# Visiting the experts of a mixture-of-experts layer group by group instead of one of each group in turn

## The diff under test

Place q now holds expert q itself: the loads take the experts in their natural order, and the selection writes `e2` in that order too.

```diff
             def load_gu(q, c):
-                e = q % NG * EPG + q // NG
+                e = q
                 sp.dma_start(gu[q % RING][:, 2 * c:2 * c + 2, :], w_gu[e, :, 2 * c:2 * c + 2, :]).then_inc(gu_loaded[q % RING][min(c, 2)], 16)

             def load_dn(q):
-                e = q % NG * EPG + q // NG
+                e = q
                 for c in range(2):
                     sp.dma_start(dn[q % RING][:, 2 * c:2 * c + 2, :], w_dn[e, :, 2 * c:2 * c + 2, :]).then_inc(dn_loaded[q % RING], 16)
...
                 for c in range(2):
-                    st.done(nv.scalar_tensor_tensor(e2[:, c, :].rearrange("p (e g) -> p g e", g=NG), g_b[:, c, :, None].to_broadcast([P, NG, EPG]), -FAR,
+                    st.done(nv.scalar_tensor_tensor(e2[:, c, :].rearrange("p (g e) -> p g e", g=NG), g_b[:, c, :, None].to_broadcast([P, NG, EPG]), -FAR,
                                                     E[:, c, :].rearrange("p (g e) -> p g e", g=NG), ALU.mult, ALU.add))
```

## The computation

```
def hierarchical_moe(h, w_route_group, b_route_group, w_route_expert, b_route_expert, w_gate_up, w_down):
    g_logits = (h @ w_route_group).astype(jnp.float32) + b_route_group
    g_idx = jnp.argmax(g_logits, axis=-1)
    ...
    e_logits = (h @ w_route_expert)...reshape(t_tok, N_GROUPS, EXPERTS_PER_GROUP) + b_route_expert
    e_logits = jnp.take_along_axis(e_logits, g_idx[:, None, None], axis=1)[:, 0]
    top_v, top_j = lax.top_k(e_logits, TOP_K)
    e_id = g_idx[:, None].astype(jnp.int32) * EXPERTS_PER_GROUP + top_j.astype(jnp.int32)
    return grouped_experts(h, e_id, e_w, w_gate_up, w_down)

# per expert e, for its rows xb:
    gu = xb @ w_gate_up[e]                                             # 1024 x 1024
    y = (jax.nn.silu(gu[:, :D_EXPERT]) * gu[:, D_EXPERT:]) @ w_down[e] # 512 x 1024
```

## Baseline

| | us |
|---|---|
| median of 3 runs (1187.14 to 1187.79) | 1187.19 |
| the profiled execution, its own time | 1183.84 |
| span of the profile | 1182.1 |
| TensorE (PE) busy | 1115.2 (94%) |
| VectorE busy | 494.3 (42%) |
| ScalarE busy | 216.6 (18%) |
| GpSimd busy | 356.1 (30%) |
| gate/up matmuls L1888, 7,168 | 410.9 |
| down matmuls L1898, 3,584 | 215.6 |

### Its profile

The page is one execution under the profiler, slowest core; times in us unless marked ns, Lnnn a source line. Parts: engine busy times, 40 slices in busy tenths (PEclk is TensorE's granted clock), DMA queues, the critical chain, the costliest instruction groups (busy, mean ns, idle before and its releaser), DMA issues.

```text
span 1182.1 us, 36565 instructions
## 1 busy us (share of the span) xinstructions
PE 1115.2 (94%) x14976; PEld 807.1 (68%) x14977; DVE 494.3 (42%) x1174; ACT 216.6 (18%) x480; POOL 356.1 (30%) x576
## 2 busy tenths in 40 slices
PE   7999999999999998899999999999999999999596
PEld 7889999998777775366766656566756666666342
DVE  3456355456999999611111111111111111111198
ACT  3331111122222221111111111111111111111333
POOL 0042321010000000244444444444444444444122
PEclk9999999999999998999999999999999999999798
DMA  9963311027322458999989379999699996499993
GB/s 314 321 181 122 126 56 37 19 72 227 112 107 107 169 188 316 413 363 412 413 322 411 109 285 413 414 377 413 238 415 415 373 413 265 188 413 412 396 347 149
DMA packets 105663, 320.43 MB, mean 271 GB/s; under 512 B 14536, under 2 KB 46424, under 8 KB 89220
## 3 DMA queue, kind: packets, MB, share of 16 engines
q1 hardware_dynamic: 91220, 288.08, 63.6%
q0 software_dynamic: 12512, 25.24, 5.9%
q10 hardware_dynamic: 1872, 6.29, 1.3%
HBM read 290.68 MB, written 33.62 MB: 274 GB/s over the span
## 4 chain that ended last, share of the span: by engine, by line
PE 73%; DVE 14%; issue 6%; DMA 4%; ACT 1%; SPq 1%; DVEq 0%; POOLq 0%; POOL 0%; ACTq 0%
PE bank L1888 33%; PE bank L1898 16%; PE bank L1547 4%; PE bank L1549 4%; PE bank L1548 4%; DVE h L1293 2%; PE bank L1534 2%; PE bank L1536 2%; PE bank L1535 2%; DVE h L1296 1%; PE bank L1594 1%; DMA sh2b<-mod_rows 1%; DVE gated L1497 1%; PE bank L1603 1%; DVE fin L1509 1%
## 5 line engine op out<-in xcount | busy, mean ns | idle before, releaser
L1888 PE MATMUL bank<-gu,xT 128*32 128x256 f32 x7168 | 410.9, 380 | 22.0 <-issue 21.1
L1888 PEld LDWEIGHTS bank<-gu,xT 128*32 128x32 f32 x7168 | 255.9, 110 | 161.4 <-issue 37.7
L1898 PE MATMUL bank<-dn,aT 128*32 128x256 f32 x3584 | 215.6, 379 | 0.5 <-DVE aT L1462 0.5
L1454 DVE STREAM_TRANSPOSE xT<-xg 128x256 f32<-128x256 f32 x113 | 50.3, 445 | 374.9 <-PE bank L1888 372.5
L1898 PEld LDWEIGHTS bank<-dn,aT 128*32 128x32 f32 x3584 | 129.6, 110 | 64.5 <-DVE aT L1462 1.0
L726 POOL DMA_INDIRECT xg<-h_rows,g_idx x116 | 121.2, 1045 | 99.4 <-POOL g_idx L723 98.4
L738 POOL DMA_INDIRECT y_rows<-y_sb,s_idx x112 | 114.7, 1024 | 112.6 <-POOL s_idx L734 98.2
L1547 PE MATMUL bank<-hT_h,win_h 128*128 128x256 f32 x384 | 110.0, 286 | 1.8 <-ACT z2T L849 1.1
L1548 PE MATMUL bank<-hT_l,win_h 128*128 128x256 f32 x384 | 107.2, 279 | 0.0
L1549 PE MATMUL bank<-hT_h,win_l 128*128 128x256 f32 x384 | 107.2, 279 | 0.0
L975 ACT ACTIVATE act_s<-bank 128x128 f32<-128x128 f32 x112 | 31.2, 278 | 374.9 <-PE bank L1888 374.9
(11 more groups left out here) (276 smaller groups left out, 1257.4 us busy)
## 6 DMA issues: line engine op xcount, KB each, us to landing
gu<-in_w_gate_up SPq DMA_DIRECT2D x128, 1024.0 KB
dn<-in_w_down SPq DMA_DIRECT2D x64, 1024.0 KB
y<-y_rows SPq DMA_DIRECT2D x24, 512.0 KB, 5.7
ada_raw<-in_w_ada SPq DMA_DIRECT2D x20, 512.0 KB, 8.1
ada_raw<-in_w_ada SPq DMA_DIRECT2D x10, 1024.0 KB, 5.9
win_raw<-in_w_in SPq DMA_DIRECT2D x8, 768.0 KB, 8.9
h_rows<-h SPq DMA_DIRECT2D x12, 512.0 KB, 2.7
fin<-x_rows SPq DMA_DIRECT2D x12, 512.0 KB, 12.9
```

Of the source, the lines that this page charges most:

```text
L1454: nv.transpose(xT[:], xg[:, u, :]).then_inc(S["xe_made"], 1)
L1888: last = mm(ps[2][g * RB:(g + 1) * RB, 0:2 * HQ], xT[:, k * RB:(k + 1) * RB], cols[:, g], start=k == 0, stop=k == KD - 1)
L1898: last = mm(ps[3][g * RB:(g + 1) * RB, 0:DQ], aT[:, k * RB:(k + 1) * RB], dn[s][:, k, g * DQ:(g + 1) * DQ], start=k == 0, stop=k == KE - 1)
```

## On the chip

The kernel now needs 2.7% more time.

The changed kernel took 1218.66 us (median of 4 runs, 1216.85 to 1222.93) against 1187.16 us for the kernel before: a ratio of 1.0272, 95% interval 1.0241 to 1.0302, or +31.5 us. The profiled execution took 1220.14 us, its span is 1218.4 us, 36.3 us more than that of the profile before.

What follows compares the result with a forecast made beforehand. The prediction took DMA transfers to bound the last 16 experts: from 886 us, 253.5 us of full queue put the first y tile near 1141 us against 1116.2 before, +25 us in all, giving 1211 us, range 1202 to 1220.

Steps and rivals of the forecast that it cites:

- The main cause: Last 16 experts: 38 blocks, about 209 us of TensorE against 262 us of transfers, so the DMA becomes the limit.
- The blocks per group, read from the distances of the load issues: Distances between load issues before the change give the four groups 31, 43, 19 and 19 blocks, 112 together.
- The start of the full stretch, load 18 near 886 us: In the weight loads: load 18 goes out near 886 us, and from there the DMA queue never empties.
- The bytes and the rate from there to the first y tile: From load 18 to the final stage's first y tile: 104.7 MB at 413 GB/s, 253.5 us.
- The path to the tile: Into the final stage: queued bytes alone set when the first y tile lands, near 1141 us against 1116.2 before.
- The final stage unchanged behind that tile: After the first y tile: the stage behind stays as before, so the sum is +25 us.
- The changed write of the selection: In the selection, which writes in the new order: its cost is negligible.
- The strongest way to not slower: Distances hide waits, small experts not at the end, DMA free before the last expert, tile's 5.66 us gone: 1181 us.

## Review

### Why the prediction was right

It was 1211 us, between 1202 and 1220, and slower; measured were 1218.66 us. The direction and the cause came as forecast; the size came out 7.7 us above the forecast and only 1.3 us below the end of the range. The forecast loss was 24 us, the measured one 31.5.

**The main cause.** The new order moves the limit of the last 16 experts from TensorE to the DMA. Groups 2 and 3 have 19 blocks each, against 31 and 43 in groups 0 and 1 (a block is up to 32 rows of one expert, 5.18 us of TensorE). Visited last, in one stretch, they need 38 blocks, 197 us, but 16 loads of weights, which follow each other every 16.6 us once the queue is full, 265 us; and the x1 rows, the constants and the first y tile of the final stage stand in the same queue behind them. In the trace after the change the DMA runs at 410 GB/s from 888 us until that tile lands at 1147.4 us (its share is 1.01; only for three us around 1139.5 it is between 0.84 and 0.96). The tile lands 31.2 us later than before; the medians differ by 31.5 us. With the changed order of blocks but the weights read in the order of before, the kernel took 1218.89 us, as slow as the change; with a small and a large group taking turns, 1179.34 us; with the changed order and half of the down weights in the last 16 loads, 1192.52 us.

**The blocks per group, read from the distances of the load issues: right.** Places count the experts from 0 in the order in which they are loaded. The weights of three experts fit at a time, and a load goes out when the expert three places before it is through, so the distance of two loads gives one expert's blocks. After the change the same counts appear in the new order. The loads of places 8, 9 and 10, for instance, go out 21.33, 21.43 and 12.08 us apart, which are the 4, 4 and 2 blocks of places 5 to 7, group 0's last three; read from the kernel before those had been 4, 4 and 2. This step carried the forecast: the profile's figures (the DMA at 271 GB/s over the span, with single slices up to 415) do not say which experts are small, nor that they would stand together.

**The start of the full stretch, load 18 near 886 us: right.** The prediction had the DMA busy without a break from the load of place 18 on. It went out at 887.86 us.

**The bytes and the rate from there to the first y tile: mis-sized by 6 us.** The prediction had 104.7 MB at 413 GB/s, 253.5 us, and the tile at 1141 us. The trace moved 106.28 MB at 410 GB/s in 259.4 us. The rows of the blocks were 7.47 MB and not 7, and the weights, x1 rows, constants and y tile 98.75 MB and not 97.5, the difference presumably parts of the later y tiles, which are issued together with the first: 1.6 MB in all, 3.8 us at 413 GB/s. The lower rate makes the other 2 us. The sum was also added up a little high: its terms as printed give 104.5 MB and not 104.7, and 886 + 253.5 is 1139.5 us and not 1141. Done exactly, it would have been some 2 us further off.

**The path to the tile: one wait was left out.** The prediction let the bytes in the queue alone set when the tile lands. In the trace the tile is issued only when the last block's rows have been scattered, 7.2 us after that block's end, before and after the change alike. These are the last matmuls of the last block and the scatter (start us, us), before:

```profile
1101.01 1.97 PE bank L1898 x32
...
1104.33 5.76 DMA y_rows<-y_sb,s_idx
```

After:

```profile
1129.57 1.97 PE bank L1898 x32
...
1132.88 5.79 DMA y_rows<-y_sb,s_idx
```

So of the 31.2 us, 28.6 came by way of the last block, which had itself waited for weights, and 2.6 by the tile's longer way through the queue (8.28 in place of 5.66 us). The last of the constants, issued ahead of the tile, landed only at 1144.9 us, so the queue still held work when the tile entered it at 1138.75 us. The forecast held nevertheless, as the last block was itself held up by the same transfers; that is read from the traces, no run parts the two.

**TensorE's slower matmuls: no term in the prediction, and none is shown.** The trace splits the 28.6 us into about 20.0 us more idle time before L1888 (42.0 against 22.0 us) and 8.2 us more in its matmuls and those of L1898 (416.2 + 218.5 against 410.9 + 215.6 us), which ran at the lower clock behind the waits. With the queue full, a quicker TensorE could have brought the tile forward only past those parts of later tiles that moved before it, by estimate 98.75 - 97.5 = 1.25 MB, 3 us at 413 GB/s. This is argued from the full queue; no run took the slower matmuls away by themselves.

**The final stage unchanged behind that tile: open.** From the tile to the end it is 71.0 us after the change and 65.9 before. 3.5 of these 5.1 us lie in the last matmuls of L1951, of which the profiles show three sets of four; the second set (start us, us) before:

```profile
1171.58 1.98 PE L1951 MATMUL bank<-fin,diag_r 128*128 128x512 f32 x4
```

After:

```profile
1203.93 3.78 PE L1951 MATMUL bank<-fin,diag_r 128*128 128x512 f32 x4
```

The same four matmuls take nearly twice as long; the granted clock there was 1.00 before and 0.50 after. In six traces this stage took 65.8 to 66.1 us in the three kernels in which TensorE had waited 9.3 to 13.4 us for the first y tile (before, a small and a large group in turn, half of the down weights), and 68.6 to 71.0 us in the three in which it had waited 16.0 to 18.7 us (the change, its order with the weights in the order of before, the groups in the order 0, 2, 1, 3). So part of the 5 us may belong to the change. Against it stands that the profile of before was 3.3 us below its median (1183.84 against 1187.16) and that of after 1.5 us above, while the medians differ by no more than the tile. There is one trace of each kernel, which does not settle it.

**The changed write of the selection: negligible, as said.** The first block starts at 491.4 us after the change and 491.5 before.

**The strongest way to not slower did not come.** The prediction gave 1181 us for the case that the distances of the issues hide waits, the small experts do not stand at the end and the DMA is free before the last expert. The small experts were where they had been read to be, and the DMA was full behind the last of them.

### What to carry to other kernels

Where weights stream through a short ring of buffers and the work per weight is unequal, balance is needed within the reach of the ring and not over the whole kernel: list work and load time per item in order of time, and look for a stretch longer than the ring in which the loads are the larger sum. What is queued behind the last loads belongs to that sum. The distances of the load issues in the trace give the work per item without any change to the kernel, and from them another order can be costed before it is built; here that gave 24 of the 31.5 us.

### What the runs showed of the hardware

Behind its longer waits for weights TensorE ran at the lower of its two clock levels. These are three windows around one wait after the change (the last three columns are granted clock, DMA share, GB/s), and the same stretch in TensorE's timeline:

```profile
1080.00:1084.00 4.00, 1.20 (x24) 0.54 (x16) 0.00 (x0) 0.00 (x0) 1.80 (x3) 0.92 1.01 413
1084.00:1088.00 4.00, 2.87 (x28) 1.38 (x32) 0.00 (x0) 0.00 (x0) 0.00 (x0) 0.50 1.03 413
1088.00:1092.00 4.00, 4.00 (x60) 1.98 (x56) 0.93 (x3) 0.66 (x2) 1.08 (x2) 0.73 1.02 424
```

```profile
1079.26 1.93 PE L1888 MATMUL bank<-gu,xT 128*32 128x256 f32 x32 [0.37 <-issue]
1085.13 3.64 PE L1888 MATMUL bank<-gu,xT 128*32 128x256 f32 x32 [3.94 <-DMA gu<-in_w_gate_up]
1088.55 2.72 PE L1898 MATMUL bank<-dn,aT 128*32 128x256 f32 x32
```

Behind a wait of 3.94 us the granted clock is 0.50, the 1.2 GHz level, and 32 matmuls take 3.64 us in place of 1.93; from about 1091 us the granted clock is 1.00 again, the 2.4 GHz level. Behind a wait of 1.47 us, at 1018.65 us, 32 of them took 1.93 us as ever. The Trainium skill, "TensorE: Matmul & The Clock Gate", section "HAM oscillation — how this bites in real kernels", describes a kernel whose work between two waits for transfers is shorter than the waits and starts at the low clock each time. This trace agrees only in part: between most of the waits the work is longer than they are (16 us behind the wait of 3.94 us), and it starts at the low clock behind some of them. That it cost the end little here is argued from the full queue, not measured.

A full DMA gave 410 GB/s over 259.4 us, weights, gathered rows and all. The Trainium skill, "HBM Reference", section "Specifications (TRN2)", gives about 358 GB/s per core when both cores of a pair stream and about 425 for a core alone; with one core at work the 410 lie above the first figure and 4% below the second.
